# Gated linear recurrence: row-tiled state updates and column-tiled values between two projections

### What is the reference?

```python
def hgrn2_mixer(xn, w_in, w_out, o_norm_g, lb):
    q, f, i, g = jnp.split(xn @ w_in, 4, axis=-1)
    fgate = lb + (1.0 - lb) * jax.nn.sigmoid(f.astype(jnp.float32))
    k = 1.0 - fgate
    ...
    bc = jnp.cumsum(chunks(jnp.log(fgate)), axis=3)
    def step(S, inp):
        qj, kj, vj, bj = inp
        ...
        attn = jnp.einsum('bhsud,bhud->bhsu', qj[:, :, :, None, :] * dec, kj)
        o = (jnp.einsum('bhsu,bhue->bhse', attn, vj)
             + jnp.einsum('bhsd,bhde->bhse', qj * jnp.exp(bj), S))
        b_last = bj[:, :, -1, :]
        S = (jnp.exp(b_last)[..., None] * S
             + jnp.einsum('bhud,bhue->bhde', kj * jnp.exp(b_last[:, :, None, :] - bj), vj))
        return S, o
    _, o = lax.scan(step, S0, (qc, kc, vc, bc))
    o = rmsnorm(o, o_norm_g).reshape(B, T, D) * jax.nn.silu(g.astype(jnp.float32))
    return o.astype(xn.dtype) @ w_out
```

### Which lines change?

The recurrence is spread between the projections, which run in the order f, i, q, g; g now has tokens on the partitions. An update uses only the 32 rows of its chunk, in KH and in the values, so the chunks of a tile take different rows of the array and write different PSUM banks; VM is gone. Scores and values are computed per chunk of 32 tokens, with a chunk's output on its own 32 partitions; AM shrinks to 32 columns for each head and tile. All states are kept, each in a place of its own, and the output has tokens on the partitions: queries are the stationary operand, states the moving one. Squares are summed along the free axis by VectorE. The gated output is transposed by TensorE for mixA, and split into o_hi and o_lo, which lie in the arena.

The diff, cut to its core (semaphores and the order of the weight stream and most of the removed lines left out):

```diff
@@ -104,7 +105,7 @@
     c["ones"] = np.ones((P, P))
     c["halves"] = (p[:, None] // DH == p[None, :] // DH)
     c["before"] = (p[:, None] < p[None, :])
-    c["causal"] = (p[:, None] // CH == p[None, :] // CH) & (p[:, None] <= p[None, :])
+    c["causal"] = p[:, None] % CH <= np.arange(CH)[None, :]
     c["restart"] = np.tile(np.arange(T)[None, :] % CH != 0, (P, 1))
     c["slots"] = np.tile(np.arange(TILE)[None, :], (P, 1))
     c["experts"] = np.tile(np.arange(E)[None, :], (P, 1))
@@ -163,29 +164,29 @@
     for b in range(4):
         job(("xT", b))
     turn[0] = 0
-    for name in ("f", "i", "g", "q"):
+    for name in ("f", "i", "q"):
         for b in range(4):
-            job((name, b))
+            job((name, b), among=range(4))
             if (name, b) == ("f", 0):
-                job(("rows", 1))
+                job(("rows", 1), among=range(4))
+            if name == "q" and b % 2 == 0:
+                for tt in range(TT):
+                    job(("KH", tt, b // 2), among=range(4))
+    for a in range(2):
+        for tt in range(TT):
+            for c in range(PER_TILE):
+                if tt * PER_TILE + c < NCH - 1:
+                    job(("U", tt, a, c), 4 + c)
+    for b in range(2):
+        job(("g", b), b)
+    job(("A",), 2)
     for tt in range(TT):
         for a in range(2):
-            job(("A", tt, a))
...
+            job(("O", tt, a), (3, 2, 4, 5)[2 * tt + a])
+    for b in range(2, 4):
+        job(("g", b), b - 2)
     for b in range(4):
-        job(("osum", b))
-    for b in range(4):
-        job(("mixA", b))
+        job(("mixA", b), (0, 2, 3, 4)[b])
     for j in range(FFN // 256):
         job(("ga", j), 2 * (j % 2))
         job(("up", j), 2 * (j % 2) + 1)
...
@@ -339,15 +344,22 @@
         QM, KM = area(4096, KC, T), area(6144, KC, T)
         QS, KE = area(8192, KC, T), area(10240, KC, T)
         VA = area(12288, TT, D)
-        GA = silu_g
...
+        GA = silu_g[:, :, :].rearrange("p (a k) t -> p a (k t)", a=TT)
+        KH = area(0, 2, TT, 4, P)
+        OG = VA
+        OSQ = area(4096, 2 * TT, 4, P)
+        o_ssq, o_rstd = area(6656, TT * HEADS_A), area(6672, TT * HEADS_A)
         dec = area(14336, KC * NCH)
         lbs = area(14336 + KC * NCH, 3, KC)
+        AM = area(14336 + KC * NCH + 3 * KC, TT * HEADS_A, CH)
+        STATE_AT = {(g, 0): None if g < 5 else 2048 + 512 * (g - 5) if g < 7 else 10240 for g in range(1, NCH)}
+        STATE_AT.update({(1, 1): 10752, (2, 1): 3072, (3, 1): 3584, (4, 1): 11264, (5, 1): 11776, (6, 1): 14936, (7, 1): 6144})
+
+        def state(g, a):
+
+            if STATE_AT[g, a] is None:
+                return xn[:, 2 * g - 2:2 * g, :].rearrange("p a t -> p (a t)").rearrange("p (h e) -> p h e", e=P)
+            return area(STATE_AT[g, a], 4, P)
 
         HF = area(0, 2, 512)
         SG = area(1024, 2, 512)
...
@@ -988,56 +984,63 @@
                 act.activation(QM[:, v, :], QM[:, v, :], ACT.Exp).then_inc(exp_qm, 1)
                 act.wait_ge(end_ready, b + 1)
                 act.activation(KE[:, v, :], KE[:, v, :], ACT.Exp).then_inc(exp_ke, 1)
-            ends = BC.rearrange("p h (c w) -> p (h c) w", w=CH)[:, :, CH - 1:CH]
-            act.activation(dec.rearrange("p (n o) -> p n o", o=1), ends, ACT.Exp).then_inc(dec_ready, 1)
-            for b in range(4):
+                if b % 2 == 1:
+                    a = b // 2
+                    ends = BC[:, 4 * a:4 * a + 4, :].rearrange("p h (c w) -> p (h c) w", w=CH)[:, :, CH - 1:CH]
+                    act.activation(dec[:, 4 * NCH * a:4 * NCH * a + 4 * NCH].rearrange("p (n o) -> p n o", o=1), ends, ACT.Exp).then_inc(dec_ready, 1)
+
+            def keys_out(a):
+
+                act.wait_ge(ke_ready, 2 * a + 2)
+                for tt in range(TT):
+                    k = filled(act, ("KH", tt, a))
+                    act.activation(KH[:, a, tt, :, :], ps[:, k, :].rearrange("p (h d) -> p h d", h=4), ACT.Copy).then_inc(bank_free[k], 1)
+
+            def first_state(a):
+
+                k = filled(act, ("U", 0, a, 0))
+                act.activation(state(1, a), ps[:, k, :].rearrange("p (h e) -> p h e", e=P), ACT.Copy).then_inc(bank_free[k], 1)
+
+            def gate_out(b):
+
                 k = filled(act, ("g", b))
-                act.activation(GA[:, 2 * b:2 * b + 2, :], ps[:, k, :].rearrange("p (h t) -> p h t", h=2),
+                act.activation(GA[:, :, 256 * b:256 * b + 256], ps[:, k, :].rearrange("p (a n) -> p a n", a=TT),
                                ACT.Silu).then_inc(bank_free[k], 1)
+
+            def heads_hi(b):
+
+                act.wait_ge(o_turned, b + 1)
+                act.activation(o_hi[:, 512 * b:512 * b + 512], ps[:, 6 + b % 2, :], ACT.Copy,
+                               scale=cols[:, ROW_O:ROW_O + 1]).then_inc(x_hi_ready, 1)
+
+            keys_out(0)
+            for b in range(2):
+                refill(make_hi, act, ("q", b))
+            first_state(0)
+            refill(make_hi, act, ("q", 2))
+            keys_out(1)
+            refill(make_hi, act, ("q", 3))
+            first_state(1)
+            for b in range(2):
+                gate_out(b)
                 refill(make_hi, act, ("g", b))
             act.preload_act_table_set("natural_log_exp_and_others")
-            for b in range(4):
...
             for tt in range(TT):
                 for a in range(2):
                     k = filled(act, ("O", tt, a))
-                    src = ps[:, k, :].rearrange("p (h t) -> p h t", h=4)
...
+                    act.activation(OSQ[:, 2 * tt + a, :, :], ps[:, k, :].rearrange("p (h e) -> p h e", e=P), ACT.Square).then_inc(osq_ready, 1)
+            act.wait_ge(ossq_ready, 2 * TT)
+            link(act.activation(o_rstd, o_ssq, ACT.Ln, bias=eps[:, :], scale=1.0 / P))
+            act.activation(o_rstd, o_rstd, ACT.Exp, scale=-0.5).then_inc(o_rstd_ready, 1)
+            gate_out(2)
+            refill(make_hi, act, ("g", 2))
+            heads_hi(0)
+            heads_hi(1)
+            gate_out(3)
+            heads_hi(2)
+            heads_hi(3)
+            refill(make_hi, act, ("g", 3))
+            act.preload_act_table_set("natural_log_exp_and_others")
             for b in range(3):
                 refill_after(make_hi, act, ("mixA", b))
             scaled_hi("mixA", ROW_FFN)
@@ -1304,10 +1307,9 @@
                 dve.tensor_sub(qm3[:, v, :], mids[:, v, :], mids[:, v, MID:MID + 1].to_broadcast([P, per, CH])).then_inc(mid_ready, 1)
                 dve.tensor_sub(ke3[:, v, :], mids[:, v, CH - 1:CH].to_broadcast([P, per, CH]), mids[:, v, :]).then_inc(end_ready, 1)
                 refill(make_lo, dve, ("i", b))
-            for b in range(4):
-                refill(make_lo, dve, ("g", b))
-
-            for b in range(4):
+
+            def queries_out(b):
+
                 v = slice(2 * b, 2 * b + 2)
                 dve.wait_ge(exp_qm, b + 1)
                 dve.wait_ge(exp_qs, b + 1)
@@ -1315,47 +1317,75 @@
                 src = ps[:, k, :].rearrange("p (h t) -> p h t", h=2)
                 link(dve.tensor_tensor(QM[:, v, :], QM[:, v, :], src, ALU.mult))
                 dve.tensor_tensor(QS[:, v, :], QS[:, v, :], src, ALU.mult).then_inc(bank_free[k], 1)
+
+            def states(tt, a):
+
+                dve.wait_ge(dec_ready, a + 1)
+                for c in range(PER_TILE):
+                    g = PER_TILE * tt + c
+                    if g == 0 or g == NCH - 1:
+                        continue
+                    k = filled(dve, ("U", tt, a, c))
+                    evacuated(dve, ("U", (g - 1) // PER_TILE, a, (g - 1) % PER_TILE))
+                    for n in range(4):
+                        at = (4 * a + n) * NCH + g
+                        last = dve.scalar_tensor_tensor(state(g + 1, a)[:, n, :], state(g, a)[:, n, :], dec[:, at:at + 1],
+                                                        ps[:, k, P * n:P * n + P], ALU.mult, ALU.add)
+                    last.then_inc(bank_free[k], 1)
+
+            def gated_heads(b):
+
+                a = b // 2
+                evacuated(dve, ("g", b))
+                for tt in range(TT):
+                    k = filled(dve, ("O", tt, a))
+                    for h in (2 * b, 2 * b + 1):
+                        at = HEADS_A * tt + h
+                        last = dve.scalar_tensor_tensor(OG[:, tt, P * h:P * h + P], ps[:, k, P * (h % 4):P * (h % 4) + P], o_rstd[:, at:at + 1],
+                                                        GA[:, tt, P * h:P * h + P], ALU.mult, ALU.mult)
+                    if b % 2 == 1:
+                        last.then_inc(bank_free[k], 1)
+                    elif tt == TT - 1:
+                        last.then_inc(gated, 1)
+
+            def heads_lo(b):
+
+                x_pieces[0] += 1
+                dve.wait_ge(x_hi_ready, x_pieces[0])
+                dve.scalar_tensor_tensor(o_lo[:, 512 * b:512 * b + 512], ps[:, 6 + b % 2, :], cols[:, ROW_O:ROW_O + 1],
```

(228 more changed lines are left out.)

27 lines of the change are left out of this document (removed).

### What does the profiler show before the change?

One profiled execution on the slowest core, in us unless ns is written; L12 is line 12 of the kernel. 1 busy time (PEld: TensorE's weight loads), 2 busy tenths in 40 slices (PEclk: granted clock), 3 DMA queues, 4 the chain that ended last, 5 costly groups with the idle time before them and its releaser, 6 DMA issues.

```text
span 1477.5 us, 35427 instructions
## 1 busy us (share of the span) xinstructions
PE 1415.1 (96%) x15792; PEld 918.9 (62%) x15792; DVE 435.8 (29%) x645; ACT 316.8 (21%) x507; POOL 149.6 (10%) x219
## 2 busy tenths in 40 slices
PE   8999899999998889999999999999999999999995
PEld 7999799999897567346346345355355344344243
DVE  6854555555565761101101110110110110110121
ACT  5833454334445662000000000000000000000000
POOL 0600010000120543200000001001001001001001
PEclk9999999999999897999999999999999999999998
DMA  9860245555898205999999999999999999999993
GB/s 278 269 200 29 80 143 198 181 179 193 125 272 270 100 8 210 386 418 417 402 418 418 398 418 418 399 418 418 399 418 412 405 418 407 411 419 397 410 406 144
DMA packets 132782, 454.83 MB, mean 308 GB/s; under 512 B 12451, under 2 KB 74108, under 8 KB 132642
## 3 DMA queue, kind: packets, MB, share of 16 engines
q1 hardware_dynamic: 126386, 435.15, 76.0%
q0 software_dynamic: 6080, 17.37, 5.1%
q10 hardware_dynamic: 176, 0.14, 0.0%
HBM read 436.51 MB, written 14.55 MB: 305 GB/s over the span
## 4 chain that ended last, share of the span: by engine, by line
PE 86%; DMA 8%; DVE 2%; ACT 2%; issue 1%; POOL 0%; SPq 0%; POOLq 0%; ACTq 0%; DVEq 0%
PE ps L1617 86%; DMA more<-in_moe_w_gu 4%; DMA ring<-in_moe_w_down 3%; DVE arena L1462 1%; DMA ring<-in_a_w_in 1%; DVE arena L1459 1%; DMA arena<-item_rows,arena 0%; PE ps L1865 0%; ACT x_hi L930 0%; ACT arena L1131 0%; ACT x_hi L960 0%; DVE arena L1463 0%; POOL arena L792 0%; ACT arena L1028 0%; ACT arena L1036 0%
## 5 line engine op out<-in xcount | busy, mean ns | idle before, releaser
L1617 PE MATMUL ps<-more,arena 128*32 128x448 f32 x3456 | 330.5, 539 | 4.8 <-DMA more<-in_moe_w_gu 4.7
L1617 PE MATMUL ps<-ring,arena 128*32 128x448 f32 x2688 | 259.7, 543 | 1.2 <-ACT arena L1198 1.2
L1586 DVE TENSOR_TENSOR arena<-arena,ps 128x448 f32<-128x448 f32 x48 | 29.8, 621 | 770.8 <-PE ps L1617 767.2
L1617 PEld LDWEIGHTS ps<-more,arena 128*32 128x32 f32 x3456 | 121.6, 110 | 209.2 <-issue 195.3
L1617 PEld LDWEIGHTS ps<-ring,arena 128*32 128x32 f32 x2688 | 95.3, 111 | 156.1 <-issue 146.7
L1617 PE MATMUL ps<-ring,between 128*32 128x256 f32 x3360 | 189.8, 379 | 0.8 <-DMA ring<-in_moe_w_down 0.7
L511 DVE TENSOR_TENSOR w_lo<-ring,w_hi 128x2048 fp32r<-128x2048 f32 x67 | 153.3, 2291 | 78.5 <-ACT w_hi L505 78.4
L1617 PEld LDWEIGHTS ps<-ring,between 128*32 128x32 f32 x3360 | 120.2, 110 | 71.4 <-issue 7.5
L505 ACT ACTIVATE w_hi<-ring 128x2048 fp32r<-128x2048 f32 x67 | 127.7, 1911 | 104.7 <-PE ps L1617 96.2
L1617 PE MATMUL ps<-x_hi,w_hi 128*128 128x256 f32 x800 | 113.1, 293 | 10.1 <-ACT x_hi L930 4.4
L1617 PE MATMUL ps<-more,between 128*32 128x256 f32 x2016 | 115.4, 379 | 0.0
(11 more groups left out here) (260 smaller groups left out, 1075.0 us busy)
## 6 DMA issues: line engine op xcount, KB each, us to landing
more<-in_moe_w_gu SPq DMA_DIRECT2D x144, 896.0 KB, 20.5
ring<-in_moe_w_gu SPq DMA_DIRECT2D x112, 896.0 KB, 19.9
ring<-in_moe_w_down SPq DMA_DIRECT2D x80, 896.0 KB, 20.9
more<-in_moe_w_down SPq DMA_DIRECT2D x48, 896.0 KB, 20.2
ring<-in_ffn_w_gu SPq DMA_DIRECT2D x22, 1024.0 KB, 5.1
ring<-in_a_w_in SPq DMA_DIRECT2D x16, 1024.0 KB, 11.3
ring<-in_ffn_w_down SPq DMA_DIRECT2D x11, 1024.0 KB, 5.0
ring<-in_w_kv SPq DMA_DIRECT2D x6, 1024.0 KB, 5.0
```

What stands on the lines that cost most here:

```text
L1586: dve.tensor_tensor(SU[:, a, :], SU[:, a, :], ps[:, b, 0:QUARTER], ALU.mult).then_inc(bank_free[b], 1)
L1617: return pe.matmul(o, w, x, start=start, stop=stop, **kw)
```

### How long did it take before?

| | |
|---|---|
| time, median of 3 runs | 1481.41 us (1477.76 to 1482.51) |
| the profiled execution's own time | 1479.12 us |
| its span in the trace | 1477.5 us |
| TensorE busy in the span | 1415.1 us (96%) |
| VectorE, ScalarE, GpSimd busy | 435.8, 316.8, 149.6 us |
| share of TensorE in the chain that ended last | 86% |
| a split of a weight block: w_hi on ScalarE, w_lo on VectorE | 1.91 and 2.29 us |

### What did the forecast say?

The prediction took TensorE to bound the stretch from the last q projection to the output projection: products of 24 us plus waits turn 50 us into about 28, 22 us less, giving 1459 us, range 1451 to 1469.

### Did it help?

Faster: a run takes 2.5% less time than it did.

| | before | after |
|---|---|---|
| median | 1481.96 us (4 runs) | 1443.57 us (4 runs, 1440.29 to 1446.00) |
| ratio | | 0.975 (95% interval 0.9732 to 0.9767) |
| profiled execution, its span | 1479.12, 1477.5 us | 1444.18, 1442.5 us |
| TensorE busy | 1415.1 us | 1385.3 us |

The change makes the kernel 38.4 us faster by the medians, 35.0 by the profiled spans.

A forecast was written before the change was run, and what follows sets the result against it.

The forecast's parts named there:

- TensorE bounds the stretch: Between the last q projection and the output projection's first product TensorE is the limit; 50 us there are the recurrence.
- tiles run side by side: Small products on parts of the array overlap, as the expert products' four column tiles do at 113 ns each.
- The strongest case for a slower kernel: Tiles not side by side in the recurrence: 61 us of products, 69 instead of 50, so 1500 us; chance of slower 0.03.
- the products, 24 us: Recurrence: scores, values and state products 13 us, updates 7, transposes of keys and gated heads 1.9 each; 43 us before.
- the waits, 4 to 6 us: TensorE's recurrence waits, 7 us before, shrink to 3 to 4 around gating, turning and splitting the last heads, 1 to 2 elsewhere.
- the stages behind should move as a block: The stages behind the recurrence are a chain of TensorE and should move as a block.

### Why was the prediction wrong: products and waits priced too high, the stages behind at nothing, the spread at 2 us?

**The main cause of the outcome.** About 22 of the 38 us come from spreading the recurrence between the projections, and about 13 from neighbouring products that lie in different row or column groups of TensorE's array. With the new products in one stretch behind all projections the kernel took 1465.4 us against 1443.6 as changed. With the updates put in an order in which neighbours share their rows it took 1448.9 (5.3 more, 3 by the ratios to the kernels before), with scores, values and state products so ordered that neighbours share their output partitions 1451.6 (8.0 more). With both undone, spread and order, the ratio to the kernel before was 1.0012 (0.9988 to 1.0037): of the gain nothing is left. That does not make the rest of the change free; in that trace the recurrence took 59.3 us against 50 before, at granted clocks of 0.50 to 0.56 for most of it. These shares hold for taking parts out of the changed kernel; the old, full-sized products spread between the projections were not run, nor both orders undone together with the spread kept.

**Right: TensorE bounds the stretch, and tiles run side by side.** Of the 19.5 us that the recurrence adds to the projections TensorE works 17.6. An update record still takes 282 ns, but 112 of them need 4.7 us of busy time side by side and 10.1 in line, that is with neighbours on the same rows. The strongest case for a slower kernel, tiles in line at 0.23 to 0.28 us a product, did not come: at full clock even in line the updates cost 0.18 us a product. Unspread and in line, at clocks near 0.5, they did cost 0.29 (16.0 us for 56).

**Wrong: the products, 24 us.** The failed step is the price of a product, taken from rows of the expert products: 0.07 us for each of 184 scores, values and state products, and 0.12, an estimate for which no row was given, for each of 56 updates. The scores took 1.3 us, the values 3.69 and the state products 3.7 (0.047 each), the updates 4.7 (0.084 each). With transposes of 4.4 that is 18 by rows, of which some overlap; without the waits the stretch holds 17.6 us. The weight load of a 128x32 tile in the experts, 72 ns a product, was taken as a floor, and it is none: the scores load tiles of the same shape and took 20 ns a product, the values with 32x32 tiles 53 ns of loads. The products gave 6 us more than forecast.

**Wrong: the waits, 4 to 6 us.** 1.9 us came, 1.4 of them for the gating of the last heads, which was expected at 3 to 4. (24 and 4 to 6 make 28 to 30; the forecast took the low end, 28.) The larger error is what stood behind it: waits counted as a small term either way (7 us before, some 5 after), so the spread seemed to give 2 us. But in one stretch only a part of what cheaper products gain can be kept, 12 us by the time of the kernel: there TensorE waited 15.8 us, 8.4 for the state chain on VectorE and 4.7 for the gating, since VectorE's chain does not shrink with the products (14.7 us before, 14.2 in the unspread kernel), and its products ran 6.4 us longer, at lower clocks. In these runs it was the independent projections beside that chain that turned the rest into time.

**Wrong: "the stages behind should move as a block".** In the profiles they are 5.1 us of the 35 shorter. The output projection took 23.2 us instead of 25.4: its first products ran at a granted clock of 0.63 before, behind a wait of 3.5 us, and at 1.00 after. With useless products in that wait the clock was 1.00 in the old kernel too, and the projection took 24.1, so the link to the wait is shown. The attention took 3.0 us less, with windows at a clock of 0.78 to 0.88 before and 1.00 after. That part is not shown to come from the change: in the profiles of the other runs it took 154.6 us with the recurrence unspread, as in the kernel before (154.3), but 151.3, as in the changed kernel, when it was unspread and in line. Why its clock differs is open. By the trace the sum is 30.5 (recurrence) + 2.1 + 3.0, less 0.4 of a later start, 35 us.

The page "TensorE: Matmul & The Clock Gate" of the Trainium skill (Part 3, packing small matmuls) states that matmuls in distinct row groups run concurrently, with a gain of 3.07 for four tiles of 512 columns. The trace agrees in kind, with 2.4 (2.82 us in line, 1.17 side by side, for 32 records of 128 columns). In its section "Why this matters for your kernels" that page of the Trainium skill also states that a single matmul of 32 rows takes the same time as one of 128. The trace agrees on the length of one record, 282 ns with 32 rows and 280 with 128, both at full clock. In a row of them it does not come out the same: a record of 32 rows costs 0.090 us even in line, one of 128 rows 0.127.

### What carries over to other kernels?

When products get cheaper on an engine that sets the time, ask which chain on another engine then sets it, and what independent work can stand beside that chain; here the spread was worth about 22 us, and the cheaper products without it about 12. When small products are laid on parts of the array, loop so that neighbours differ in the part they use: the loop order was worth 13 us here, as the sum of two runs (5.3 and 8.0). And read each stretch with its granted clock: 32 records of scores took 5.4 us at 0.69 and 3.8 at 1.00.

### What did the runs show of the hardware?

A busy TensorE did not always hold its clock. In the unspread kernel with products in line, 26.3 us of unbroken work ran at 0.56, after a stretch in which the engine had waited; in the kernel before with filled waits, the clock was 1.00 from 136 to 143 us and 0.50 from 147 to 152 although the engine had been busy since 132, last with state products of 32 columns. Behind filled waits the clock rose to 1.00 in the three places where it had been low (0.69, 0.68 and 0.63), but it fell in another place, the sum of squares, that had been at 1.00. What decides it beyond the waits is not settled by these runs.
